# A fourth 64-slot expert block, and the attention output, router and seating chain cut by token tile and by half

**Trace summary.** One profiled execution on the slowest core, in us unless ns is written; L12 is line 12 of the kernel. 1 busy time (PEld: TensorE's weight loads), 2 busy tenths in 40 slices (PEclk: granted clock), 3 DMA queues, 4 the chain that ended last, 5 costly groups with the idle time before them and its releaser, 6 DMA issues.

```text
span 1392.0 us, 18009 instructions
## 1 busy us (share of the span) xinstructions
PE 1336.8 (96%) x6740; PEld 1086.1 (78%) x6740; DVE 1077.3 (77%) x934; ACT 855.6 (61%) x723; POOL 6.7 (0%) x43
## 2 busy tenths in 40 slices
PE   6999999989979999999999999999989999999996
PEld 5989999978867888888766788866778886678884
DVE  5774554557659887888789888878988878899884
ACT  4344443334435676767677776677867767777772
POOL 0010000000000000000000000000000000000000
PEclk9999999999978999999999999999999999999998
DMA  9655555544096998999899999989999989999950
GB/s 328 217 181 172 182 182 189 192 150 151 1 332 242 346 354 311 378 357 359 316 393 396 392 394 375 367 328 393 393 393 393 369 313 388 394 395 394 393 211 33
DMA packets 194224, 419.21 MB, mean 301 GB/s; under 512 B 8544, under 2 KB 40800, under 8 KB 194144
## 3 DMA queue, kind: packets, MB, share of 16 engines
q1 hardware_dynamic: 193136, 415.83, 81.7%
q10 hardware_dynamic: 1008, 2.24, 0.5%
HBM read 416.99 MB, written 1.05 MB: 300 GB/s over the span
## 4 chain that ended last, share of the span: by engine, by line
PE 90%; DVE 6%; issue 2%; ACT 1%; DMA 0%; DVEq 0%; ACTq 0%
PE bank L1291 63%; PE bank L1554 14%; PE bank L1571 5%; DVE low L970 2%; PE bank L1627 2%; PE bank L1546 1%; PE bank L1585 1%; DVE low L798 1%; PE bank L1300 1%; PE bank L1465 1%; PE bank L1633 1%; PE bank L1634 1%; PE bank L1486 0%; ACT w_hi L624 0%; DVE newton L818 0%
## 5 line engine op out<-in xcount | busy, mean ns | idle before, releaser
L970 DVE TENSOR_TENSOR low<-ring,w_hi 128x2048 fp32r<-128x2048 f32 x318 | 718.4, 2287 | 93.9 <-ACT w_hi L624 93.2
L624 ACT CAST w_hi<-ring 128x2048 fp32r<-128x2048 f32 x318 | 599.6, 1909 | 140.8 <-PE bank L1291 128.8
L1291 PE MATMUL bank<-w_hi,gT_hi 128*128 128x512 f32 x560 | 224.1, 400 | 3.8 <-issue 3.8
L1291 PE MATMUL bank<-w_hi,gT_lo 128*128 128x512 f32 x560 | 220.9, 394 | 0.0
L1291 PE MATMUL bank<-low,gT_hi 128*128 128x512 f32 x560 | 220.8, 394 | 0.0
L1291 PE MATMUL bank<-xT_hi,w_hi 128*128 128x256 f32 (+1 forms) x512 | 143.1, 280 | 0.0
L1291 PE MATMUL bank<-xT_hi,low 128*128 128x256 f32 (+1 forms) x512 | 143.0, 279 | 0.0
L1291 PE MATMUL bank<-xT_lo,w_hi 128*128 128x256 f32 (+1 forms) x512 | 142.9, 279 | 0.0
L798 DVE TENSOR_TENSOR low<-ring,w_hi 128x2048 fp32r<-128x2048 f32 x56 | 126.3, 2287 | 21.3 <-ACT w_hi L540 21.2
L1291 PEld LDWEIGHTS bank<-w_hi,gT_hi 128*128 128x128 f32 x560 | 105.1, 188 | 28.5 <-issue 4.7
L1291 PEld LDWEIGHTS bank<-low,gT_hi 128*128 128x128 f32 x560 | 105.1, 188 | 25.5
(11 more groups left out here) (237 smaller groups left out, 1670.2 us busy)
## 6 DMA issues: line engine op xcount, KB each, us to landing
ring<-in_od_exp_wg SPq DMA_DIRECT2D x112, 1024.0 KB, 8.6
ring<-in_od_exp_wu SPq DMA_DIRECT2D x112, 1024.0 KB, 8.4
ring<-in_od_exp_wd SPq DMA_DIRECT2D x112, 1024.0 KB, 8.6
ring<-in_ev_ffn_wg SPq DMA_DIRECT2D x11, 1024.0 KB, 5.2
ring<-in_ev_ffn_wu SPq DMA_DIRECT2D x11, 1024.0 KB, 5.1
ring<-in_ev_ffn_wd SPq DMA_DIRECT2D x11, 1024.0 KB, 4.8
ring<-in_ev_w_in SPq DMA_DIRECT2D x10, 1024.0 KB, 10.3
ring<-in_od_w_qkv SPq DMA_DIRECT2D x5, 1024.0 KB, 5.1
```

The lines of the kernel that those rows point to most:

```text
L624: nc.scalar.copy(w_hi[:, (FRONT + i) % SPLITS, :], ring[q % RING][:]).then_inc(hi_ready, 1)
L970: nc.vector.tensor_tensor(low[q % RING][:], ring[q % RING][:], w_hi[:, (FRONT + i) % SPLITS, :].bitcast(F32), ALU.subtract).then_inc(lo_re ...
L1291: ins = mm(dst, fixed, moving, start=start and i == 0, stop=stop and i == 2)
```

**Old kernel.**

| | before |
|---|---|
| median of 3 runs | 1392.74 us (1390.18 to 1393.77) |
| profiled execution, own time | 1393.83 us |
| its span | 1392.0 us |
| mean granted TensorE clock | 0.984 |
| TensorE matmul busy | 1336.8 us (96%) |
| VectorE busy | 1077.3 us (77%) |
| ScalarE busy | 855.6 us (61%) |
| chain that ended last | 90% TensorE, 6% VectorE |
| HBM read | 416.99 MB |

**Computes.**

```python
h = h + swa_sink_attention(rms_norm(h, od_norm1_g), ...)      # ends in o @ w_o + b_o
xn = rms_norm(h, od_norm2_g)                                  # h * rsqrt(mean(h*h) + eps) * g
logits = xn @ router_w                                        # 256 x 8
top_vals, top_idx = lax.top_k(logits, 2)
gates = softmax(top_vals)
for each token and each of its two experts e:                 # 512 pairs
    h += gate * ((silu(xn @ wg[e]) * (xn @ wu[e])) @ wd[e])   # wg, wu 1024x3584, wd 3584x1024
return rms_norm(h, final_norm_g)
```

**Modification.**

- Places 1, 3, 5 and 7 are narrow. They take the ranks 4, 5, 6 and 7; the places 2, 4 and 6 are wide with ranks 1, 2 and 3. Block 0 is wide as before.
- The attention output is computed by tile and half of the columns. The residual add, the gain and the transposes follow each half. `xn` holds h times gain at first; the router takes these unscaled tokens, ScalarE scales `xn` by 1/rms behind the transposes, and the difference of the two top logits is scaled in the exponential.
- The seats of tile 0 are found and its tokens gathered (`gather_tile(0)`) ahead of those of tile 1.
- `place_experts` is split into four functions, which run in the parts 1 to 4 of block 0.
- The pieces of the attention output are released after the last tile and half.

The diff, cut to its core (counts of semaphores left out):

```diff
@@ -57,8 +57,8 @@
 BLOCKS = 2 * NE
 PAIRS = 3
 HALF = P // 2
-NARROW = (2, 4, 6)
-RANK_AT = (0, 1, 5, 2, 6, 3, 7, 4)
+NARROW = (1, 3, 5, 7)
+RANK_AT = (0, 4, 1, 5, 2, 6, 3, 7)
 
...
@@ -663,25 +669,42 @@
                 nc.scalar.activation(sink_e[:, a, :], sink_e[:, a, :], ACT.Exp).then_inc(sink_ready, 1)
             if i == 10:
                 turned_hi(12, 0, OT_BANKS)
+        split_hi(WO0 + 3)
+        expert_his((None, 0, 0), 0, 2)
         turned_hi(12, 1, OT_BANKS)
-        split_hi(WO0 + 3)
-        expert_his((None, 0, 0), 0, 1)
-
-
-        for a in range(TT):
-            norm_square(3, a)
-            if a == 0:
-                expert_his((None, 0, 0), 1, 2)
-            for i in range(2):
-                if (a, i) == (1, 0):
-                    expert_his((None, 0, 0), 2, AHEAD)
-                act.wait_ge(norm_t, 16 + 2 * a + i + 1)
-                nc.scalar.copy(xT[:, 4 * i:4 * i + 4, P * a:P * a + P],
-                               bank[OT_BANKS[2 * a + i]][:].rearrange("p (k t) -> p k t", k=4)).then_inc(xTr_ready, 1)
-        act.wait_ge(diff_ready, 1)
-        nc.scalar.activation(p2[:], diff[:], ACT.Exp).then_inc(p2_ready, 1)
-
-        nc.scalar.activation(table_warm[:], ones[:, 0:1], ACT.Silu)
+
+
+        def square_half(a, half):
+
+            act.wait_ge(h_added, 8 + 2 * a + half + 1)
+            if a + half:
+                act.wait_ge(sq_ready, 3 * TT + 2 * a + half)
+            nc.scalar.activation(e_a[:], h[:, a, N * half:N * half + N], ACT.Square,
+                                 accum_out=ssq_half[:, a, half:half + 1]).then_inc(sq_ready, 1)
+
+        def turned_tokens(a, half):
+
+            act.wait_ge(norm_t, 16 + 2 * a + half + 1)
+            nc.scalar.copy(xT[:, 4 * half:4 * half + 4, P * a:P * a + P],
+                           bank[OT_BANKS[2 * a + half]][:].rearrange("p (k t) -> p k t", k=4)).then_inc(xTr_ready, 1)
+
+        def scale_tokens(a):
+
+            act.wait_ge(rstd_ready, a + 1)
+            nc.scalar.activation(xn[:, a, :], xn[:, a, :], ACT.Copy, scale=rstd[:, a:a + 1]).then_inc(xs_ready, 1)
+
+        for half in range(2):
+            square_half(0, half)
+        for half in range(2):
+            turned_tokens(0, half)
+        square_half(1, 0)
+        scale_tokens(0)
+        expert_his((None, 0, 0), 2, 3)
+        turned_tokens(1, 0)
+        expert_his((None, 0, 0), 3, 4)
+        square_half(1, 1)
+        turned_tokens(1, 1)
+        scale_tokens(1)
 
 
         def gathered_hi(b, narrow):
...
@@ -758,14 +781,19 @@
                                  ACT.Copy, scale=0.0).then_inc(ey_hi_ready, 2)
 
         gathered_hi((None, 0, 0), False)
+        act.wait_ge(diff_ready, 1)
+        for a in range(TT):
+            nc.scalar.activation(p2[:, a:a + 1], diff[:, a:a + 1], ACT.Exp, scale=rstd[:, a:a + 1]).then_inc(p2_ready, 1)
+        nc.scalar.activation(table_warm[:], ones[:, 0:1], ACT.Silu)
         no_outputs()
-        expert_block((None, 0, 0), False, "wide")
+        expert_his((None, 0, 0), 4, AHEAD)
+        expert_block((None, 0, 0), False, "narrow")
         act.wait_ge(routed, 1)
         with act.Fori(0, PAIRS) as i:
-            expert_block((i, 2, 1), False, "narrow")
-            expert_block((i, 2, 2), True, "wide")
+            expert_block((i, 2, 1), True, "wide")
+            expert_block((i, 2, 2), False, "narrow")
         most = nc.scalar.value_load(count_max[0:1, 0:1], min_val=0, max_val=T + HALF)
...
@@ -1073,40 +1101,71 @@
         evacuate_probs(10)
         evacuate_probs(11)
         normalise(1)
-        turned_lo(12, 1, OT_BANKS)
         split_lo(WO0 + 3)
         expert_los((None, 0, 0), 0, 1)
+        turned_lo(12, 1, OT_BANKS)
+        expert_los((None, 0, 0), 1, 2)
         dve.wait_ge(dve_const, 1 + TT)
 
 
-        for a in range(TT):
-            add_to_h(2, FRONT - 1, WO_ACC, a)
-            norm_scale(3, a)
-        expert_los((None, 0, 0), 1, 2)
-        for a in range(TT):
+        def add_attention(a, half):
+
+            if (a, half) == (1, 1):
+                dve.wait_ge(piece_used, FRONT)
+            else:
+                dve.wait_ge(acc_done, 6 + 2 * a + half + 1)
+            c = slice(N * half, N * half + N)
+            nc.vector.tensor_tensor(h[:, a, c], h[:, a, c], bank[WO_ACC[2 * a + half]][:], ALU.add).then_inc(h_added, 1)
+            dve.wait_ge(h_added, 8 + 2 * a + half + 1)
+            nc.vector.tensor_tensor(xn[:, a, c], h[:, a, c], gain[1][:, c], ALU.mult).then_inc(xn_ready, 1)
+
+        def token_rstd(a):
+
+            dve.wait_ge(sq_ready, 3 * TT + 2 * a + 2)
+            then(nc.vector.tensor_tensor(ssq[:, a:a + 1], ssq_half[:, a, 0:1], ssq_half[:, a, 1:2], ALU.add))
+            then(nc.vector.tensor_scalar(neg_var[:, a:a + 1], ssq[:, a:a + 1], -1.0 / D, -EPS, ALU.mult, ALU.add))
+            rsqrt((a,))
+            nc.vector.tensor_copy(ssq[:, a:a + 1], rstd[:, a:a + 1]).then_inc(rstd_ready, 1)
+
+        def choose(a):
+
             dve.wait_ge(logits_done, a + 1)
-            then(nc.vector.tensor_copy(logits[:, a, :], bank[OT_BANKS[2 * a]][:, 0:NE]))
-            then(nc.vector.max(top_v[:, a, :], logits[:, a, :]))
-            then(nc.vector.max_index(top_i[:, a, :], top_v[:, a, :], logits[:, a, :]))
-            then(nc.vector.tensor_scalar(top_f[:, a, :], top_i[:, a, 0:2], 1.0, None, ALU.add))
-            for i in range(2):
-                then(nc.vector.tensor_scalar(oh[:, a, i, :], iota_s[:, 0:NE], top_f[:, a, i:i + 1], None, ALU.is_equal))
+            scores = bank[a][:, 0:NE]
+            then(nc.vector.max(top_v[:, a, :], scores))
+            then(nc.vector.max_index(top_i[:, a, :], top_v[:, a, :], scores))
+            then(nc.vector.tensor_copy(top_f[:, a, :], top_i[:, a, 0:2]))
+            then(nc.vector.tensor_tensor(oh[:, a], expert_at[:].unsqueeze(1).broadcast_to([P, 2, NE]),
+                                         top_f[:, a, :].unsqueeze(2).broadcast_to([P, 2, NE]), ALU.is_equal))
             nc.vector.tensor_tensor(sel[:, a, :], oh[:, a, 0, :], oh[:, a, 1, :], ALU.add).then_inc(sel_ready, 1)
-            if a == 0:
-                expert_los((None, 0, 0), 2, 3)
+
+        def seat_tokens(a):
+
+            dve.wait_ge(sel_ready, a + 1)
+            dve.wait_ge((rank0_done, rank_done)[a], 1)
+            seat_in = bank[5 - a][:, 0:NE]
+            then(nc.vector.tensor_tensor(slot_e[:, a, :], sel[:, a, :], seat_in, ALU.mult))
+            nc.vector.tensor_scalar(pick[:, a, :], iota_s[:], slot_e[:, a, 0:1], None, ALU.is_equal).then_inc(pick_ready, 1)
+
+        dve.wait_ge(ld_gain[1], 16 * 2)
+        dve.wait_ge(pool_narrow, 1 + 2 * NE)
+        for half in range(2):
+            add_attention(0, half)
+        token_rstd(0)
+        add_attention(1, 0)
+        choose(0)
+        seat_tokens(0)
+        expert_los((None, 0, 0), 2, 3)
+        add_attention(1, 1)
+        token_rstd(1)
+        choose(1)
+        seat_tokens(1)
         nc.vector.tensor_tensor(diff[:], top_v[:, :, 1], top_v[:, :, 0], ALU.subtract).then_inc(diff_ready, 1)
-        dve.wait_ge(rank_done, 1)
-
-        then(nc.vector.tensor_tensor(slot_e[:], sel[:], bank[4][:, 0:TT * NE].rearrange("p (a e) -> p a e", a=TT),
-                                     ALU.mult))
-        for a in range(TT):
-            nc.vector.tensor_scalar(pick[:, a, :], iota_s[:], slot_e[:, a, 0:1], None, ALU.is_equal).then_inc(pick_ready, 1)
-        then(nc.vector.tensor_copy(count_e[:], bank[4][:, TT * NE:(TT + 1) * NE]))
+        then(nc.vector.tensor_copy(count_e[:], bank[4][:, NE:2 * NE]))
         expert_los((None, 0, 0), 3, 4)
 
...
@@ -1189,11 +1253,17 @@
         def expert_block(b, n, narrow, follows, first=False):
 
             at = AHEAD
-            nb = (b[0], 1, 0)
+            nb = narrow_place(b)
             for j in range(EU):
                 g, up, d = expert_pieces(j)
                 if first and j == 1:
-                    place_experts()
+                    weigh_experts()
+                if first and j == 2:
+                    rank_experts()
+                if first and j == 3:
+                    order_experts()
+                if first and j == 4:
+                    seat_all()
                 if j:
                     expert_los(b, at, min(g + 2 + AHEAD, EP), narrow)
                     at = min(g + 2 + AHEAD, EP)
...
@@ -1505,38 +1575,80 @@
             if i == 10:
                 turn(o_tok, 0, OT_BANKS, (o_ready, 0))
 
-        def attention_out(i, tiles):
-            rows_product(WO0 + i, (2 * i, 2 * i + 1), xT_hi, xT_lo, WO_ACC, i == 0, i == 3, tiles)
+        def attention_out(i, a, half):
+
+            p = WO0 + i
+            pe.wait_ge(lo_ready, p + 1)
+            for kk in range(2):
+                k, c = 2 * i + kk, slice(N * half, N * half + N)
+                ins = mm3(bank[WO_ACC[2 * a + half]][:], True, (hi(p, 2)[:, kk, c], lo(p, 2)[:, kk, c]),
```

(149 more changed lines are left out.)

**Effect.** The edit saved 2.9% of the run time.

| | before | after |
|---|---|---|
| median | 1392.5 us (4 runs, 1390.2 to 1393.8) | 1351.1 us (4 runs, 1350.0 to 1353.2) |
| ratio | | 0.9706, 95% interval 0.9689 to 0.9723 |
| span of the profiled execution | 1392.0 us | 1349.6 us |
| TensorE busy | 1336.8 us (96%) | 1304.4 us (97%) |
| mean granted TensorE clock | 0.984 | 0.991 |

The kernel became 41.4 us faster, 10 us more than forecast and 1 us outside the range. The chain that ended last, of the kernel after, shows the same things as the earlier trace rows: the end of the front, the two halves of the first gather (L1642), and the later gathers (L1658) at every second block.

What follows compares the result with a forecast made beforehand. The prediction took TensorE to bound the expert blocks, and a serial chain through VectorE and ScalarE the stretch ahead of block 0. Its terms: 1392.7 - 19 - 11 - 3 + 1 = 1361 us, range 1352 to 1372.

Steps and rivals of the forecast that it cites:

- The fourth narrow block: Last place turned from wide to narrow: a wide block takes 126.5 us, a narrow one about 107.7, so -19 us.
- The transfers: Expert blocks: pairs keep their alternation, queues move about 380 GB/s, TensorE stays busy 117.65 of 118.75 us; a narrow block fits.
- The front: Attention output's end to first gather's end: tile 0's work moves ahead, 11 to 12 us stays in series; net -11 us.
- The seating chain and the later loads: Block 0: four parts remove TensorE's 3.1 us wait, -3 us; first expert loads starting later cost 1 us.
- The other side: Rank 4 expert exceeds 64 tokens, eight more wide blocks run, about 2370 us; slower by over 0.3% had chance 0.05.

**Why the prediction was right in kind and too small.**

The main cause of the 41.4 us is the fourth narrow block: with it alone, and the old front, the kernel took 1363.8 us in place of 1393.1 (-29.3). With the front, router and seating chain alone it took 1382.8 (-10.3). The two sum to 39.6. By the traces the terms are: the narrow block 24.6, the two jumps 4.4, one slow stretch of the clock less 1.6, the front 7.5, block 0 behind it 4.4; together 42.5, against 42.4 us between the spans.

**The fourth narrow block: right mechanism, the term was mis-sized.** The prediction said that a wide block turned narrow saves 19 us, as the wide block at place 1 took 126.5 us and the pair of a narrow and a wide block behind it 234.2, which leaves 107.7. This step failed. The wide block in the pair is not the wide block at place 1: it stood behind a narrow block and took 130 us, so the narrow one takes 104.3. The difference between gathers is 22.2 us. To it come the last products, which the narrow block ends with 16 in 4.0 us where the wide one has 24 in 5.9, and the wait for VectorE ahead of them at the end of the kernel, 0.9 us in place of 1.4: 24.6 in sum. With all blocks written out, so that no jump differs, the step measured 24.9 us in place of 19.

**Not foreseen: the loop.** Six of the blocks run in a loop of three rounds on each engine, so there are two jumps back. The old loop jumped behind a narrow block, the new one jumps behind a wide one. At both jumps of the kernel before, TensorE idled 1.2 and 2.7 us while it waited for nothing that the profile shows, and the 48 products behind were 0.3 us slower each time. With the same blocks written out without jumps these were gone and the kernel took 1387.6 us in place of 1392.9 (-5.3). With the new places the loop and the same blocks written out took 1363.8 and 1362.7 us, which the scatter does not tell apart, and the trace of the loop has no such idle time. So some 4 us of the gain are the removed cost of two jumps. The rows give the sum independently of these medians: 24.6 for the narrow block, 4.4 for the idle times and the slower products behind them, and 1.6 as one stretch less ran at a lower clock, 30.6 us in place of the 30.5 by which the seven blocks behind the second gather became shorter. The jumps of all three engines were moved or removed together, so no run shows that TensorE's own is the one that costs.

The Trainium skill bears on this: its page "Runtime: NRT & Kernel Launch", section "Instruction fetch mechanics", says that each engine fetches its instructions in order through a DMA queue of its own, and that a taken branch to a target outside what is held forces a fetch and stalls the engine. The trace agrees that the idle times stand at jumps: behind a narrow block, 5 of 5 jumps in three kernels show one (1.2, 2.7, 2.7, 2.7 and 1.2 us), and 19 hand-overs from narrow to wide without a jump show none. At all ten jumps, and nowhere in the expert blocks of the kernels without jumps, packets of 16 KB start 3 to 7 us apart on a queue of kind "instruction", and behind the five narrow blocks the next block's first product starts 1.7 to 1.8 us after such a packet landed. It does not agree that every jump stalls the engine: four of five behind a wide block left no idle time, as 24 products were still running until 1.6 to 2.2 us after the landing. That TensorE waited for this packet is read from these times; no run changed the fetch alone.

**The transfers.** The prediction said that they allow a fourth narrow block, as they keep their alternation. That held: narrow blocks took 104.3 us at places 1, 3 and 5, and in the last one, too, TensorE waited for no weights from memory.

**The front.** The prediction had -11 us up to the end of the first gather; the trace shows -7.5 (419.5 to 412.1). The products of tile 0 that it moved ahead, estimated at 4 to 6 us of TensorE, now stand between those of the attention output, which ended 6.5 us later (397.5 us in place of 391.0). What stayed in series behind that took 14.5 us in place of the estimated 11 to 12. One step of it failed: the prediction had the first half of the gather hidden, and it is not. It takes 3.6 us at the lower clock and stands between the router products and the seat products of tile 1, whose input was ready 2.5 us before it ended. Also not counted was a split of an expert's weights on VectorE (2.20 us): it held the last add until 1.0 us after the attention output had ended. The clock did fall less over the whole front, with 0.94 in place of 0.79 from 391 to 403 us, but not at its end: from 403.0 to 412.1 us it was 0.51, as low as before (0.50 to 413.2). So each half of the gather took 3.6 us, where a whole one takes 3.57 us within the blocks.

**The seating chain and the later loads.** Predicted were -3 us for the wait behind the chain and +1 for the later loads, -2 together; block 0 became 4.4 us shorter from the first gather's end to the second gather. The wait of 3.1 us fell to 0.6, and the clock behind it stayed up: before, the granted clock was 0.89 from 430 to 450 us, after it was 1.00 from 420 to 450. The later loads cost nothing that shows in the waits of TensorE. How much of the 4.4 is the split into four parts was not tried. The front (3.5 us less than predicted) and this term (2.4 more) missed in opposite ways, so that their sum, 11.9 by the traces and 10.3 alone in the kernel, came near the predicted 13 partly by luck.

**The other side.** The risk that the expert of rank 4 has more than 64 tokens did not come true: the eight further blocks did not run.

**What to carry to other kernels.**

Do not take the price of one part of a pair by subtracting a part measured elsewhere: find the start of each part in the trace and read the parts behind their own neighbours. When a change exchanges the order in a loop body, it also moves the jump; look at the first products behind each jump for idle time without a releaser, look at the instruction queue beside it, and write the loop out once to see what it costs. A chain shortened by overlap still ends at the engine's lower clock where its rest has gaps, so price its products by rows at that level.

**What the runs showed of the hardware.**

- A jump back cost TensorE 1.2 or 2.7 us in each of 5 cases behind a narrow block, and nothing in 4 of 5 cases behind a wide one; in the fifth (the kernel before with its loop started one block later) it cost 4.16 us, 2 us after the first products of the next block. At all ten a 16 KB packet on the instruction queue landed 1.6 to 2.2 us before the first product of the next block. Behind a narrow block this packet started 3.8 to 3.9 us after the engine's last wait had ended; with 16 products of 3.95 us between, 2.7 us of idle time remained, with 5.5 us 1.2. The idle time of 4.16 us ended 1.4 us after a second packet had landed. Why that one came so late was not tried.
- The same wait of 2.0 us for VectorE was followed by 16 products in 3.95 us at some places and in 5.5 us (granted clock 0.69) at others, in one execution of one kernel. This moves single wide blocks by 1.6 us (126.8 or 128.4 between gathers); at a jump it cost nothing, as the idle time behind the slow products was shorter by as much.
- Behind an idle time of 2.7 us at a jump the granted clock was 1.00 over the next 2 us in the kernel before, and 0.50 in the changed kernel with the old blocks, where 48 products took 12.84 us in place of 11.46.
